# The dense layer's norm factor moved behind the gate and up products, its input halves made during the output projection

## The diff under test

The dense layer's input halves no longer hold the norm factor. During the output projection, as soon as a chunk of hT is complete, ScalarE writes VH = hT × norm weight rounded to its high half, and VectorE writes VL, what is left, both in buffers of their own. The gate 0 product runs ahead of the sum of squares, and the 12 filler matmuls behind that sum are left out here. The norm factor goes into its own buffer, ffn_rstd. VectorE drains each gate bank with a multiplication by it; ScalarE's Silu then works in place in SBUF, where before it drained the bank itself. For up, VectorE multiplies the Silu by the factor too, before it multiplies it with the up bank: silu(r·g)·r·u.

```diff
             order += [("wo", d) for d in range(DC)]
-            order.append(("ssq", 1))
             for i in range(0, FC, JC):
                 order += [(k, f) for k in ("g", "u") for f in range(i, min(i + JC, FC))]
+            order.insert(order.index(("g", 1)), ("ssq", 1))
...
+        VH = at("ffn_in_hi", W_END + 4 * T + 2 * T + 3 * P, [P, DC, T], F32R)
+        VL = at("ffn_in_lo", W_VTOK, [P, DC, T], F32R)
...
+        ffn_rstd = small[:, 2 * T:3 * T]
...  (TensorE)
                 fin(i, task)
-                keep_clock(12)
+                if k == 2:
+                    keep_clock(12)
...
-                    sum_squares(1)
                     for i in range(0, FC, JC):
                         for k in ("g", "u"):
                             for f in range(i, min(i + JC, FC)):
                                 product((k, f), range(DC),
-                                        (lambda c: pe.wait_ge(u_ready, c + 1)) if (k, f) == ("g", 0) else None)
+                                        (lambda c: pe.wait_ge(u_ready, c + 1)) if (k, f) == ("g", 0) else None,
+                                        VH, VL)
+                                if (k, f) == ("g", 0):
+                                    sum_squares(1)
...  (ScalarE)
                     for c in range(DC):
                         split_hi(act, UNIT_OF[("wo", c)] + AHEAD)
                         drained(act, ("wo", c))
+                        act.activation(VH[:, c, :], hT[:, c, :], ACT.Identity,
+                                       scale=vecT[:, 16 + c:17 + c]).then_inc(xh_ready, 1)
                         act.activation(SQ[:, c, :], hT[:, c, :], ACT.Square).then_inc(sq_ready, 1)
-                    inverse_root(1)
-                    halves(1)
+                    split_hi(act, UNIT_OF[("g", 0)] + AHEAD)
+                    inverse_root(1, ffn_rstd)
...
                         for f in range(i, i + n):
-                            split_hi(act, UNIT_OF[("g", f)] + AHEAD)
-                            task = ("g", f)
-                            full(act, task)
-                            drain(act.activation(SGF[:, f % JC, :], gbank(task)[:, 0:T], ACT.Silu), task)
+                            if f > 0:
+                                split_hi(act, UNIT_OF[("g", f)] + AHEAD)
+                            drained(act, ("g", f))
+                            act.activation(SGF[:, f % JC, :], SGF[:, f % JC, :], ACT.Silu).then_inc(silu_ready, 1)
                         for f in range(i, i + n):
                             split_hi(act, UNIT_OF[("u", f)] + AHEAD)
                             act_high(f)
...  (VectorE)
                         drain(dve.tensor_tensor(hT[:, d, :], hT[:, d, :], gbank(task)[:, 0:T], ALU.add), task)
-                    drained(dve, ("wo", DC - 1))
-                    normed(1, 16)
+                        for c in ((d - 1,) if 0 < d < DC - 1 else (d - 1, d) if d else ()):
+                            dve.wait_ge(xh_ready, DC + c + 1)
+                            dve.scalar_tensor_tensor(VL[:, c, :], hT[:, c, :], vecT[:, 16 + c:17 + c],
+                                                     VH[:, c, :].bitcast(F32), ALU.mult, ALU.subtract
+                                                     ).then_inc(u_ready, 1)
...
                         for f in range(i, i + n):
                             split_lo(dve, UNIT_OF[("g", f)] + AHEAD)
+                            if f == 0:
+                                dve.wait_ge(rstd_ready, 1)
+                            task = ("g", f)
+                            full(dve, task)
+                            drain(dve.tensor_tensor(SGF[:, f % JC, :], gbank(task)[:, 0:T], ffn_rstd, ALU.mult), task)
                         for f in range(i, i + n):
                             task = ("u", f)
                             split_lo(dve, UNIT_OF[task] + AHEAD)
+                            dve.wait_ge(silu_ready, f + 1)
+                            dve.tensor_tensor(SGF[:, f % JC, :], SGF[:, f % JC, :], ffn_rstd, ALU.mult
+                                              ).then_inc(silu_scaled, 1)
                             full(dve, task)
-                            drained(dve, ("g", f))
+                            dve.wait_ge(silu_scaled, f + 1)
                             if f >= 2:
                                 dve.wait_ge(al_ready, f - 1)
                             drain(dve.tensor_tensor(ACTF[:, f % 2, :], SGF[:, f % JC, :], gbank(task)[:, 0:T],
```

More of the change, by code:

```diff
@@ L479, in build @@
         sq_ready = sem("squares_ready")
+        silu_ready = sem("dense_silu_ready")
+        silu_scaled = sem("dense_silu_scaled")
         rstd_ready = sem("rstd_ready")
@@ L748, in split_products, with product @@
                 return i
-            def product(task, order=range(DC), ready=None):
+            def product(task, order=range(DC), ready=None, hi=XH, lo=XL):
                 n = UNIT_OF[task]
@@ L756, in product @@
                 fin(split_products(gbank(task)[:, 0:T], True,
-                                   [(wh[:, c, :], wl[:, c, :], XH[:, c, :], XL[:, c, :]) for c in order],
+                                   [(wh[:, c, :], wl[:, c, :], hi[:, c, :], lo[:, c, :]) for c in order],
                                    True, True, ready), task)
@@ L1161, in input_norm, with inverse_root @@
                                    scale=vecT[:, c:c + 1]).then_inc(xh_ready, 1)
-            def inverse_root(k):
+            def inverse_root(k, dst):
                 task = ("ssq", k)
                 full(act, task)
-                drain(act.activation(rstd, gbank(task)[:, 0:T], ACT.Ln, scale=1.0 / D, bias=eps_t[:, 0:1]), task)
+                drain(act.activation(dst, gbank(task)[:, 0:T], ACT.Ln, scale=1.0 / D, bias=eps_t[:, 0:1]), task)
                 drained(act, task)
-                act.activation(rstd, rstd, ACT.Exp, scale=-0.5).then_inc(rstd_ready, 1)
+                act.activation(dst, dst, ACT.Exp, scale=-0.5).then_inc(rstd_ready, 1)
             def halves(k):
                 for c in range(DC):
-                    act.wait_ge(uf_ready, DC * (k - 1) + c + 1)
+                    act.wait_ge(uf_ready, c + 1)
                     act.copy(XH[:, c, :], UF[:, c, :]).then_inc(xh_ready, 1)
@@ L1214, in _ @@
                 else:
-                    inverse_root(2)
+                    inverse_root(2, rstd)
                     halves(2)
```

## The computation

```python
def rmsnorm(x, w):
    y = xf * lax.rsqrt(jnp.mean(xf * xf, axis=-1, keepdims=True) + EPS)
    return (y * w.astype(jnp.float32)).astype(x.dtype)

def swiglu(h, w1, w3, w2):
    return (jax.nn.silu(h @ w1) * (h @ w3)) @ w2
...
    h = h + (jnp.concatenate([o_hg, o_da], axis=-1) @ w_out[l]).astype(h.dtype)
    u = rmsnorm(h, norm_ffn[l])
    if l % 2 == 0:
        ff = swiglu(u, dense_w1[i], dense_w3[i], dense_w2[i])     # 1024 -> 2816 -> 1024
    ...
    h = h + ff.astype(h.dtype)
```

## The kernel as it stood

| what | value |
|---|---|
| median of 3 runs | 1595.94 us (1591.69 to 1597.18) |
| the profiled execution, time | 1598.55 us |
| the profiled execution, span | 1596.8 us |
| PE busy | 1547.5 us, 97% |
| DVE busy | 1251.0 us, 78% |
| ACT busy | 1081.4 us, 68% |
| mean granted clock | 0.985 |
| chain that ended last, PE's share | 88% |
| 228 to 350 us (gate and up): PE, DVE, ACT busy | 122.00, 66.88, 54.15 us |

### Its profile

How to read it: one execution, slowest core, us unless ns; L and a number is a source line. 1 busy time by engine, 2 the same in 40 slices (tenths; PEclk the granted TensorE clock), 3 DMA queues, 4 the chain that set the end, 5 groups by cost and what they waited for, 6 DMA issues and landing times.

```text
span 1596.8 us, 24714 instructions
## 1 busy us (share of the span) xinstructions
PE 1547.5 (97%) x8723; PEld 1343.4 (84%) x8723; DVE 1251.0 (78%) x1455; ACT 1081.4 (68%) x1387; POOL 124.7 (8%) x111
## 2 busy tenths in 40 slices
PE   9999999999999899999999999999999999999993
PEld 8988899999998878888888888888888888888883
DVE  4488655554448766999999999999999999999996
ACT  4366554443447655887887887887787787787784
POOL 0005100000001611001001001001001001002001
PEclk8999999999999998999999999999999999999997
DMA  7532144454443169999999999999999999999961
GB/s 265 180 123 90 54 159 159 140 192 170 159 155 110 54 214 342 387 378 356 395 369 372 390 369 367 394 369 369 394 367 369 394 374 367 393 381 357 396 254 64
DMA packets 193213, 446.69 MB, mean 280 GB/s; under 512 B 7559, under 2 KB 9892, under 8 KB 193140
## 3 DMA queue, kind: packets, MB, share of 16 engines
q1 hardware_dynamic: 187616, 430.01, 73.2%
q0 software_dynamic: 5056, 15.31, 2.6%
q10 hardware_dynamic: 468, 0.40, 0.1%
HBM read 438.98 MB, written 8.81 MB: 280 GB/s over the span
## 4 chain that ended last, share of the span: by engine, by line
PE 88%; DVE 6%; ACT 3%; issue 2%; DMA 1%; POOL 0%; DVEq 0%; SPq 0%; POOLq 0%; ACTq 0%
PE bank L746 80%; PE bank L1078 2%; PE bank L843 1%; DVE w_lo L462 1%; PE bank L871 1%; DMA ring<-in_w_in_dram 1%; ACT w_hi L1425 1%; PE bank L718 1%; DVE w_lo L1802 1%; DVE tiles L1637 0%; PE bank L734 0%; PE bank L1049 0%; DVE tiles L1521 0%; PE bank L818 0%; PE bank L703 0%
## 5 line engine op out<-in xcount | busy, mean ns | idle before, releaser
L1802 DVE TENSOR_TENSOR w_lo<-ring,w_hi 128x1024 fp32r<-128x1024 f32 x675 | 810.3, 1222 | 80.2 <-ACT w_hi L1425 50.8
L1425 ACT CAST w_hi<-ring 128x1024 fp32r<-128x1024 f32 x675 | 708.6, 1055 | 159.0 <-PE bank L746 158.2
L746 PE MATMUL bank<-w_hi,xg_hi 128*128 128x512 f32 x896 | 355.2, 396 | 3.5 <-DVE w_lo L1802 2.6
L746 PE MATMUL bank<-w_lo,xg_hi 128*128 128x512 f32 x896 | 349.4, 390 | 0.0
L746 PE MATMUL bank<-w_hi,xg_lo 128*128 128x512 f32 x896 | 349.1, 390 | 0.0
L462 DVE TENSOR_TENSOR w_lo<-ring,w_hi 128x1024 fp32r<-128x1024 f32 x138 | 175.4, 1273 | 144.4 <-ACT w_hi L455 144.3
L746 PE MATMUL bank<-x_hi,w_hi 128*128 128x272 f32 x864 | 256.7, 297 | 7.5 <-ACT vtok L1207 4.5
L746 PE MATMUL bank<-x_hi,w_lo 128*128 128x272 f32 x864 | 251.6, 291 | 0.0
L746 PE MATMUL bank<-x_lo,w_hi 128*128 128x272 f32 x864 | 250.9, 290 | 0.0
L746 PEld LDWEIGHTS bank<-w_hi,xg_hi 128*128 128x128 f32 x896 | 168.2, 188 | 42.9 <-DVE w_lo L1802 9.1
L746 PEld LDWEIGHTS bank<-w_lo,xg_hi 128*128 128x128 f32 x896 | 168.1, 188 | 35.9
(11 more groups left out here) (269 smaller groups left out, 1416.9 us busy)
## 6 DMA issues: line engine op xcount, KB each, us to landing
ring<-in_moe_w_dram SPq DMA_DIRECT2D x338, 1024.0 KB, 7.4
ring<-in_w_in_dram SPq DMA_DIRECT2D x14, 2048.0 KB, 8.2
ring<-in_dense_w_dram SPq DMA_DIRECT2D x14, 2048.0 KB, 7.7
ring<-in_w_out_dram SPq DMA_DIRECT2D x4, 2048.0 KB, 7.8
y_rows<-expert_y POOLq DMA_DIRECT2D x16, 256.0 KB, 4.2
ring<-in_dense_w_dram SPq DMA_DIRECT2D x2, 1536.0 KB, 6.9
ring<-in_dense_w_dram SPq DMA_DIRECT2D x2, 1024.0 KB, 5.1
y_rows<-tiles POOLq DMA_DIRECT2D x3, 512.0 KB, 8.9
```

Source lines behind the costliest of these rows:

```text
L746: i = pe.matmul(out, *((w, x) if w_first else (x, w)), start=start and k == 0 and p == 0, stop=stop and k == len(pairs) - 1 and p == 2)
L1425: act.copy(WH[:, (len(UNITS) + m) % NW, :], src).then_inc(hi_ready, 1)
L1802: dve.tensor_tensor(WL[:, i, :], src, WH[:, i, :].bitcast(F32), ALU.subtract).then_inc(lo_ready, 1)
```

## Measured

Run time went up by 0.78%.

The changed kernel takes 1606.83 us (median of 4 runs, 1604.46 to 1609.39) against 1595.05 us for the kernel before (4 runs): ratio 1.0078, 95% interval 1.0056 to 1.0101, so about 12.4 us slower (8.9 to 16.1 by the interval). The profiled execution took 1604.46 us, its span is 1602.7 us. TensorE has less to do than before and the kernel is slower; VectorE is 14 us busier (1251.0 before).

The account below looks back on a forecast made before the run. TensorE's products (about 3.01 us each) bound it, with an equally long ScalarE-VectorE loop. From 220.4, gate steps add 60.4 us, up steps 76.7: last product 357.5 instead of 350.12, about 7.4 us net; 1603 us, 8 in 10 between 1597 and 1608.

Parts of the forecast that it names:

- The loop has no slack: Before up steps: ScalarE and VectorE hand over each weight unit in series, 3.03 us, as long as TensorE's chain of products.
- The gate steps: After the change, multiply, Silu, weight high half and weight low half run in series, about 3.02 us a step.
- TensorE's lead hides the lag only for a while: Three units and three banks of lead; the down projection awaits the last up drain, so about 7.4 us net is paid.
- The front gets 4 us shorter: Gate 0 directly follows the output projection, ending at 211.9; sums end at 215.6, where gate 1 starts, 4 us earlier.
- held up slightly: Gate 0 after the output projection: delayed slightly because input halves add 0.33 us to ScalarE's part of each step.
- Start of the loop: Multiply of gate 1 put at 220.4, as ScalarE starts late behind root, first scaling and a table load.
- Up step: Scaling the Silu adds some 0.43 us plus 0.03 us for its signal: about 3.49 us against TensorE's 3.01.
- Nothing later changes: After the last up is drained, from the down projection on, the change adds or saves no further time.

## Review

### Why the prediction was right, and which terms were too small

- **The main cause.** The kernel became about 12.4 us slower (1606.83 us against 1595.05). The change puts the scaling of the Silu by the norm factor into a loop in which ScalarE and VectorE wait for each other, once per up step. The step rose from 3.03 to 3.55 us, where TensorE's product takes 3.00, and 22 such steps add 11.4 us that the down projection has to wait for. With only the scaling moved ahead of the weight's low half, same operations and same count, the loop is 11.68 us shorter and the kernel takes 1591.12 us, 0.9984 of the kernel before, where the change as made is at 1.0078.
- **"The loop has no slack": right.** VectorE was busy for 66.88 of 122 us in the stretch before and ScalarE for 54.15, yet the one operation put between the low half and the product lengthened the step by its whole 0.52 us. TensorE's product was put at 3.01 us; before it was 3.03, as long as the loop, so that trace can't tell which of the two set the step. With the factor left out the product took 3.00 us and the up step 3.01. The gate steps, where multiply and Silu now follow one another, came out at 3.01 us, as foreseen at 3.02. Without any factor TensorE set the pace (129.03 us for 1032 matmuls) and the kernel took 1591.53 us.
- **"TensorE's lead hides the lag only for a while": right.** It waited for drained banks from 264 us on, and 6.8 us at once before the down projection. With 2.8 us of filler matmuls put ahead of gate 8 the stretch from gate 1 to the last product with up still took 138.25 us, against 138.22.
- **"The front gets 4 us shorter": half of it came, and half of that by chance.** Counted from ScalarE's first weight half of the output projection, gate 1's product began at 32.9 us instead of 35.3, 2.4 us earlier. But about 1.3 us of this is a fall of TensorE's clock to half at the start of the stretch, in the one profiled execution of the kernel before; the change gave about 1.1 us. TensorE kept its pace through the output projection while the other two engines fell to 3.42 us a step, so it stood 2.4 us in gate 0, behind 18 of its 24 matmuls, for the low half of the input. The prediction had it held up slightly. Its clock fell to 0.50 behind that wait, and the last six matmuls of gate 0 and the sum of squares ran partly at half speed.
- **Start of the loop, mis-sized by 2.2 us.** It was put at 36.0 us from the start of the stretch to the multiply of gate 1, and measured 38.14. In the kernel with the scaling moved, whose clock stayed at 1.00 through 206 to 215 us, it was 36.93, so the fall is worth 1.2 us. Half a microsecond more came from the output projection, where the last sum into the residual came at 26.18 us; steps longer by 0.33 us, as foreseen, would have given about 25.7. The high half scaled by the norm weight occupies ScalarE for 0.43 us until its next operation starts, where 0.33 had been taken. The remaining half is the longer stop in gate 0. The Trainium skill, ScalarE: Activation LUTs, section "What ACT_TABLE_LOAD costs", states that a pointer operand of one value per partition adds some 93 ns to an activation. The trace agrees: 0.52 us for the scaled output, 0.42 us for the Square of the same size behind it.
- **Up step, mis-sized by 1.1 us in all.** 3.49 was forecast, 3.55 measured: from the start of the scaling to the start of the product are 0.52 to 0.54 us in the trace, where 0.46 was taken.
- **"Nothing later changes": this step failed.** The down projection took 64.79 us instead of 63.13, because TensorE's clock was at half after the 6.8 us wait. With filler matmuls in that wait it stayed at 1.00 and the same matmuls took 63.15 us. The Trainium skill, TensorE: Matmul & The Clock Gate, section "What's actually happening", says that the clock of TensorE is gated by how busy the engine has been recently, between 1.2 and 2.4 GHz. The trace agrees, with 0.50 behind the wait and 1.00 with fillers in it.
- The three add up: 7.4 forecast, plus 2.2, 1.1 and 1.7, is 12.4 us; the ratio of 1.0078 gives 12.4. That they meet to a tenth is luck: the interval of the ratio reaches from 8.9 to 16.1 us, and without the fall of the clock in the one trace before the traces would differ by about 13.7.

### What to carry to other kernels

Before putting an operation on an engine that looks half idle, write down the loop of hand-overs it would join, from one start to the next, and compare its length with the pace of the bound engine; here 0.5 us in a loop that was already as long as TensorE's product (both 3.03 us) decided the change, and the busy shares did not show it. If the operation's inputs are ready early, place it where that engine waits for its partner: the same scaling cost 11.7 us behind the low half, and in front of it nothing measurable (1591.12 us, against 1591.53 us without any factor). A wait of the matmul engine is paid a second time afterwards, by the work that then runs at the lower clock (1.6 us after 6.8 us here).

### What the runs showed of the hardware

- A wait of 2.4 us in gate 0 was followed by half clock in all four traces that had it. In the fifth, with the scaling moved, the same wait was 1.1 us and the clock stayed at 1.00. That difference came from earlier: its clock was at 0.84 and 0.73 in 180 to 188 us, so the output projection's products ended 1.3 us later and there was less to wait for. Lost clock in one place made up for some in another.
- The wait of 2.9 us before the down projection in that same kernel already cost nearly as much (64.67 us) as the one of 6.8 us (64.79); with 0.5 us, in the kernel without the factor, it cost nothing (63.13).
- Moving one VectorE operation by one place, with no work added or taken away, changed a stretch of 138.22 us by 11.68 us, while both engines involved stayed idle for a third of it or more (VectorE busy 85.2 us of 138.2, ScalarE 57.5).
- Matmuls of the same shape started 126.1 ns apart where they read the old input buffers and 125.0 ns apart where they read the new ones, at a granted clock of 1.00 in both; the cause is open.
